# Forget-gate attention with the causal mask in the gate rows, a third logit block in another bank, rounded k squares, and low weights by adding transfers

## What was changed

1. **Mask.** `identr`, `caus` and the mask matmuls go. The forget row of a head is stored four times in memory, once for each block's length (1280 columns), and loaded whole into one buffer CB. POOL then sets -1e30 above the diagonal in the last 128 columns of each of the four pieces, with two selects (`causal_gpsimd`); DVE waits for them (`b_mask`).
2. **Banks.** The third block of logits goes to bank 2, the fourth to bank 4, for all heads but the last. The sums of squares of the next head and the values product (now in the order of blocks 2, 0, 1, 3) wait until the block in bank 2 has been read.
3. **k squares.** For heads 1 to 14 the squares of k are split like those of q: ACT writes SQHI[1], POOL makes SQLO[1] with two more instructions, and the sum is two rounded matmuls.
4. **Low weights.** `summed` now also holds for the chunks of heads 1 to 15. ACT writes a negative high part, and POOL issues two adding transfers, first in its step, ahead of the mask and the squares.
5. q and k have one buffer each instead of two, the diagonals of the convolution layers lie in HT, and a tile of the second block lies in the convolution taps' place.

```diff
-            return i == 0 and n == 1 or any(f < i < f + KE + (KE // 2 if n == 0 else 0) or i == f + KE + KE // 2 + 1 for f in FIRST_A)
+            return i == 0 and n == 1 or i in HEAD_CHUNK[1:] or any(f < i < f + KE + (KE // 2 if n == 0 else 0) or i == f + KE + KE // 2 + 1 for f in FIRST_A)
...
         def scores_tensor(pe, h):
...
             for i in range(NB):
-                b, n = banks[4 + i % 2], (i + 1) * P
-                if i >= 2:
-                    pe.wait_ge(b_ttr, h, i - 2)
...
+                if i == 0:
+                    pe.wait_ge(*((b_ttr, h - 1, 3) if h else (b_ft,)))
+                elif i == 1:
+                    pe.wait_ge(*((b_ttr, h - 1, 1) if h else (b_e8,)))
+                elif i == 2:
+                    pe.wait_ge(*((b_var, h, 0) if h < 15 else (b_ttr, h, 0)))
                 else:
-                    pe.wait_ge(b_ft)
-                pe.mm(b[:, 0:n], QN[s][:, i * P:(i + 1) * P], KN[s][:, 0:n], True, False)
-                pe.mm(b[:, i * P:n], identr[:, :], caus[:, :], False, True).then_inc(b_s, h, i)
+                    pe.wait_ge(b_ttr, h, 0 if h < 15 else 1)
+                pe.mm(logit_bank(h, i), QN[:, i * P:(i + 1) * P], KN[:, 0:(i + 1) * P], True, True).then_inc(b_s, h, i)
+
+        def logit_bank(h, i):
+            return banks[((4, 5, 2, 4) if h < 15 else (4, 5, 4, 5))[i]][:, 0:(i + 1) * P]
...
         def statistics_tensor(pe, h):
...
+            if h:
+                pe.wait_ge(b_ttr, h - 1, 2)
...
-            pe.mm(banks[7][:, :], ones[:, :], SQS[1], True, True).then_inc(b_stat, h, 1)
+            if h in WHOLE:
+                pe.mm(banks[7][:, :], ones[:, :], SQS[1], True, True).then_inc(b_stat, h, 1)
+            else:
+                pe.wait_ge(b_sqlo, h, 1, 1)
+                pe.mm(banks[7][:, :], onesr[:, :], SQHI[1], True, False)
+                pe.mm(banks[7][:, :], onesr[:, :], SQLO[1], False, True).then_inc(b_stat, h, 1)
...
+        def forget_rows_gpsimd(pool, h):
+            pool.wait_ge(b_negc_out, NB - 1)
+            pool.dma(CB, bass.AP(negc_rows.tensor, h * 1280, [[0, P], [1, 1280]])).then_inc(b_cb, h, by=16)
+
+        def causal_gpsimd(pool, h):
+            pool.wait_ge(b_cb, h)
+            for n, (first, step) in enumerate(((384, 384), (1024, P))):
+                blocks = CB[:, first:first + 2 * step].rearrange("p (b c) -> p b c", c=step)[:, :, 0:P]
+                pool.select(blocks, ALU.is_ge, NEG, [[0, 2], [-1, P]], 1).then_inc(b_mask, h, n)
+
+        def square_low_gpsimd(pool, h, half):
+            pool.wait_ge(b_raw, h, half)
+            if h:
+                pool.wait_ge(b_stat, h - 1, half)
+                if half == 0 or h - 1 not in WHOLE:
+                    pool.wait_ge(b_sqlo, h - 1, half, 1)
+            pool.tt(SQS[half], RAW[half], RAW[half], ALU.mult).then_inc(b_sqlo, h, half, 0)
+            pool.wait_ge(b_sqlo, h, half, 0)
+            pool.tt(SQLO[half], SQS[half], SQHI[half], ALU.subtract).then_inc(b_sqlo, h, half, 1)
...
+            forget_rows_gpsimd(pool, 0)
             for h in range(16):
-                pool.wait_ge(b_negc_out)
-                if h >= 2:
-                    pool.wait_ge(b_ttr, h - 2, 3)
-                pool.dma(CB[h % 2], bass.AP(negc_rows.tensor, h * T, [[0, P], [1, T]])).then_inc(b_cb[h % 2], h, by=16)
                 split_lo(pool, HEAD_CHUNK[h] + 1)
-                pool.wait_ge(b_raw, h, 0)
                 if h:
-                    pool.wait_ge(b_stat, h - 1, 0)
-                    pool.wait_ge(b_sqlo, h - 1, 1)
-                pool.tt(SQS[0], RAW[0], RAW[0], ALU.mult).then_inc(b_sqlo, h, 0)
-                pool.wait_ge(b_sqlo, h, 0)
-                pool.tt(SQLO, SQS[0], SQHI, ALU.subtract).then_inc(b_sqlo, h, 1)
+                    causal_gpsimd(pool, h - 1)
+                square_low_gpsimd(pool, h, 0)
+                if h < 15:
+                    if h:
+                        square_low_gpsimd(pool, h, 1)
+                        pool.wait_ge(b_ttr, h - 1, 3)
+                        forget_rows_gpsimd(pool, h)
                 if h in (3, 7, 11):
                     split_lo(pool, V_CHUNK[(h + 1) // 4] + 1)
                     split_lo(pool, V_CHUNK[(h + 1) // 4] + 2)
             for k in range(2):
                 part_low(pool, 1, k, BZ[k])
+            pool.wait_ge(b_ttr, 14, 3)
+            forget_rows_gpsimd(pool, 15)
+            causal_gpsimd(pool, 15)
```

More of the change, by code:

```diff
@@ L327, in halves @@
             return [t[:, 0, :], t[:, 1, :]] if kind == "out" else [t[:, :, 0:256], t[:, :, 256:512]]
+        V_CHUNK = [FIRST_B + 9 + 6 * g for g in range(4)]
+        HEAD_CHUNK = [FIRST_B + 9 + 6 * (h // 4) + 2 + h % 4 for h in range(16)]
         w_landed = [sig("w_landed0"), sig("w_landed1")]
@@ L842, in build_program @@
         REST = DGS[1]
-        DIAG = [ar(A0 + 8 * T + i * P, P) for i in range(5)]
+        DIAG = [HT[:, i * P:(i + 1) * P] for i in range(5)]
         MV, MRS = ST[:, 384:392], ST[:, 392:396]
@@ L1369, in build_program @@
         B1 = 29 * T + 1280
[L1370 to L1379, removed]
+        RAW = [ar(B1 + i * T) for i in range(2)]
+        QN, KN = ar(B1 + 2 * T), ar(B1 + 3 * T)
+        CB, C_OFF = ar(B1 + 4 * T, 1280), [1152, 896, 512, 0]
+        WHOLE = (0, 15)
+        NEGC = ar(B1 + 7 * T)
+        E8, BY2 = RB2, [RB, ar(B1 + 6 * T + 256)]
+        LF, FB = ar(B1 + 8 * T, 64), ar(B1 + 8 * T + 64, 16)
+        BF, BAB, BEX, BMN = (ar(B1 + 8 * T + 80 + 64 * n, 64) for n in range(4))
+        TRI, FT = RAW[0], KN[0:16, :]
+        SQHI, SQLO = ([MR[:, (2 * n + i) * T:(2 * n + i + 1) * T] for i in range(2)] for n in range(2))
+        negc_rows = nc.dram_tensor("negc_rows", (16, 1280), F32).ap()
         def values_tensor(pe, g):
             for part in range(2):
-                for tb in range(NB):
+                for tb in (2, 0, 1, 3):
                     if part == 0:
@@ L1586, in logits_vector @@
                     dve.wait_ge(b_t, h - 1, i)
-                dve.ttr(BP[i], banks[4 + i % 2][:, 0:n], CB[h % 2][:, 0:n], -1.0, 3e38, ALU.add, ALU.min,
+                dve.ttr(BP[i], logit_bank(h, i), CB[:, C_OFF[i]:C_OFF[i] + n], -1.0, 3e38, ALU.add, ALU.min,
                         small(1, "b_max", h, i)).then_inc(b_ttr, h, i)
@@ L1644, in values_scalar @@
             split_hi(act, V_CHUNK[g] + 2)
-            for tb in (0, 2):
+            for tb in (2, 0):
                 act.wait_ge(b_v, g, 1, tb)
@@ L1687, in layer_b_scalar @@
                         act.wait_ge(b_stat, h - 1, 0)
-                    act.act(SQHI, banks[0][:, :], ACT.Square).then_inc(b_sq, h, 0)
+                    act.act(SQHI[0], banks[0][:, :], ACT.Square).then_inc(b_sq, h, 0)
                 if h >= 2:
@@ L1695, in layer_b_scalar @@
                         act.wait_ge(b_stat, h - 1, 1)
-                    act.act(SQS[1], banks[1][:, :], ACT.Square).then_inc(b_sq, h, 1)
+                    act.act(SQS[1] if h in WHOLE else SQHI[1], banks[1][:, :], ACT.Square).then_inc(b_sq, h, 1)
                 if h >= 2:
@@ L1901, in build_program @@
         SPT = [take(1280) for _ in range(2)]
-        SETS = [[[take((i + 1) * P) for i in range(NB)] for _ in range(2)]]
+        SETS = [[[take((i + 1) * P) for i in range(NB)], [take((i + 1) * P) for i in range(3)] + [CW[:, 0:T]]]]
         taken[0] = over
```

52 lines of the change are left out of this document (20 added, 32 removed).

## The computation

```python
def forgetting_attention_mixer(h, w_in, f_bias, q_norm_g, k_norm_g, w_out):
    proj = h @ w_in
    q, k, v, z, f_logit = jnp.split(
        proj, [D_INNER, 2 * D_INNER, 3 * D_INNER, 4 * D_INNER], axis=-1)
    q = rms_norm(q.reshape(b, s_len, FOX_HEADS, FOX_HEAD_DIM), q_norm_g)
    k = rms_norm(k.reshape(b, s_len, FOX_HEADS, FOX_HEAD_DIM), k_norm_g)
    log_f = jax.nn.log_sigmoid((f_logit + f_bias).astype(jnp.float32))
    c = jnp.cumsum(log_f, axis=1).transpose(0, 2, 1)
    # logits[t, s] = q_t.k_s / sqrt(Dh) + c[t] - c[s] for s <= t, else -inf
    # o = softmax(logits) @ v, in blocks of 128 queries
    return (o * jax.nn.silu(z)) @ w_out
```

## Where the time went without the edit

| | |
|---|---|
| median of 3 runs | 2593.09 us (2592.34 to 2593.69) |
| profiled execution | 2595.1 us |
| its span | 2593.4 us |
| TensorE busy | 98% |
| DVE, ACT, POOL busy | 58%, 47%, 58% |
| mean granted TensorE clock | 0.995 |

### Profiler output for the unedited kernel

One profiled execution on the slowest core, in us unless ns is written; L12 is line 12 of the kernel. 1 busy time (PEld: TensorE's weight loads), 2 busy tenths in 40 slices (PEclk: granted clock), 3 DMA queues, 4 the chain that ended last, 5 costly groups with the idle time before them and its releaser, 6 DMA issues.

```text
span 2593.4 us, 31658 instructions
## 1 busy us (share of the span) xinstructions
PE 2550.9 (98%) x12033; PEld 2053.5 (79%) x12033; DVE 1508.7 (58%) x2432; ACT 1230.6 (47%) x1942; POOL 1515.2 (58%) x935
## 2 busy tenths in 40 slices
PE   8999999999999999999999999999999999999998
PEld 6777787877777787888888877878876778788887
DVE  6999764165585714444450799976498743532202
ACT  5887644254564623222232588764335553422322
POOL 3999666444444366444455399966535547644653
PEclk9999999999999999999999999999999999999999
DMA  7775432222212122222222677543322142222221
GB/s 198 176 178 141 123 113 86 101 74 90 78 61 82 49 98 97 95 95 95 96 94 97 135 181 174 144 114 112 124 91 86 67 142 98 82 98 98 98 98 65
DMA packets 64275, 280.30 MB, mean 108 GB/s; under 512 B 7259, under 2 KB 7435, under 8 KB 50556
## 3 DMA queue, kind: packets, MB, share of 16 engines
q1 hardware_dynamic: 49308, 225.11, 25.3%
q0 software_dynamic: 14816, 53.16, 9.9%
HBM read 229.93 MB, written 5.84 MB: 91 GB/s over the span
## 4 chain that ended last, share of the span: by engine, by line
PE 82%; DVE 12%; ACT 3%; issue 2%; DMA 1%; POOL 1%; DVEq 0%; SPq 0%; POOLq 0%; ACTq 0%
PE ps L64 80%; DVE AR L81 4%; DVE AR L73 2%; DVE ps L81 2%; PE ps L67 2%; DVE HL L81 1%; ACT L70 1%; ACT AR L70 1%; ACT HT L70 1%; DVE X L73 1%; POOL AR L73 0%; DMA WR<-in_weights 0%; DMA AR<-in_x 0%; DVE SM L73 0%; DVE ST L97 0%
## 5 line engine op out<-in xcount | busy, mean ns | idle before, releaser
L73 POOL TENSOR_TENSOR WL<-WR,WH 128x1024 fp32r<-128x1024 f32 x324 | 819.1, 2549 | 759.0 <-ACT WH L70 759.0
L64 PE MATMUL ps<-HH,WH 128*128 128x512 f32 x3080 | 1223.7, 398 | 4.4 <-ACT HH L70 1.2
L64 PE MATMUL ps<-HL,WH 128*128 128x512 f32 x3080 | 1192.1, 390 | 1.3 <-DVE HL L81 1.3
L64 PE MATMUL ps<-HH,WL 128*128 128x512 f32 x3080 | 1094.5, 390 | 2.7 <-DMA WL<-WR 2.6
L64 PEld LDWEIGHTS ps<-HH,WH 128*128 128x128 f32 x3080 | 578.2, 188 | 147.7 <-issue 15.7
L64 PEld LDWEIGHTS ps<-HL,WH 128*128 128x128 f32 x3080 | 578.6, 188 | 126.5 <-issue 7.7
L64 PEld LDWEIGHTS ps<-HH,WL 128*128 128x128 f32 x3080 | 578.0, 188 | 124.7 <-DMA WL<-WR 3.7
L70 ACT ACTIVATE WH<-WR 128x1024 fp32r<-128x1024 f32 (+1 forms) x405 | 409.2, 1047 | 491.9 <-PE ps L64 446.9
L81 DVE SCALAR_TENSOR_TENSOR ps<-AR,VEC,ps 128x512 f32<-128x512 f32 x654 | 454.4, 750 | 16.1 <-ACT ps L70 9.0
L73 POOL TENSOR_TENSOR AR<-AR 128x512 f32<-128x512 f32 x200 | 308.6, 1858 | 14.3 <-ACT AR L70 7.1
L70 ACT ACTIVATE AR<-ps 128x512 f32<-128x512 f32 (+3 forms) x265 | 132.0, 522 | 264.6 <-PE ps L64 168.4
(11 more groups left out here) (178 smaller groups left out, 2139.5 us busy)
## 6 DMA issues: line engine op xcount, KB each, us to landing
WR<-in_weights SPq DMA_DIRECT2D x106, 1024.0 KB, 4.8
WR<-in_weights SPq DMA_DIRECT2D x194, 512.0 KB, 4.6
WL<-WR POOLq DMA_DIRECT2D x81, 512.0 KB, 5.7
AR<-negc_rows POOLq DMA_DIRECT2D x16, 256.0 KB, 3.5
gate_rows<-WR SPq DMA_DIRECT2D x14, 256.0 KB, 2.0
AR<-gate_rows SPq DMA_DIRECT2D x14, 256.0 KB, 3.5
AR<-in_x SPq DMA_DIRECT2D x2, 1024.0 KB, 5.9
AR<-bias_by_distance POOLq DMA_DIRECT2D x1, 2048.0 KB, 10.2
```

What stands on the lines that cost most here:

```text
L64: return Op(None if self.e is None else self.e.matmul(o, l, r, start=first, stop=last, skip_group_check=True))
L73: return Op(None if self.e is None else self.e.tensor_tensor(o, a, b, op))
```

## Forecast, written ahead of the run

TensorE, busy 98% of the span, was taken as the bound; gains over 15 head intervals plus the tail summed to 25.2 us, taking the 2593.1 us median to 2567.9 us, range 2562 to 2582.

## On the chip

The edit saved 0.9% of the run time.

The change makes the kernel faster: 2570.44 us, median of four runs (2568.04 to 2571.78), against 2593.39 for the kernel before in runs beside it; the ratio is 0.991, 95% interval 0.9898 to 0.9923. The forecast was 2567.9 us. The profiled execution took 2571.78 us, with a span of 2570.0, against the 2593.4 of before.

What follows compares the result with a forecast made beforehand.

Steps and rivals of the forecast that it cites:

- Heads 1 and 2: First intervals of the attention loop: head 1 gains 3.0 us, ending at POOL's chain; head 2 gains 2.7.
- Mask: Four mask matmuls leave each head's scores on TensorE: 0.12 to 0.16 us each, 0.55 a head, all on the path.
- Third block in bank 2: TensorE's hole before the third score, waiting until bank 4 is read, goes: 0.43 us a head.
- hole of q and k: TensorE's wait before the first score goes as DVE no longer stands still for POOL: 0.45 us in six ordinary heads.
- k squares: One fp32 matmul in k's sum becomes two rounded ones in 14 heads: 0.40 us a head.
- Heads 3, 7, 11 and 15: Heads where POOL still splits the next chunk and q and k set the pace: only mask and bank gain, 0.98 each.
- Tail: Latency chain behind the last head's sums until 908 us: the masks in it give 0.5 us.
- POOL's chain: POOL's issues, selects and squares in a head end at 16.9 us, needed at 17.85: 0.9 us to spare.
- Rival 1: k squares come late from POOL in 11 heads, up to 1.45 us each: about 2575 us expected; chance 0.18.
- Rival 2: DVE still stands still for POOL's selects or issues, so the q, k hole stays: 2573 us; chance 0.09.
- Rival 3: Low weights land late for a head's first product, making the kernel slower, 2607 or 2616 us; chance 0.06.
- Rival 4: Something behind 908 us, a projection load or clock fall, gives the gain back: 2590 us; chance 0.07.

Runs made afterwards that it cites:

- the dummy masks: Changed kernel with a rounded 128-column matmul of ones put back behind each score, where the mask matmul stood: 2577.26 us, ratio 0.9935.
- the fills: Changed kernel with two or four fills of unused columns on POOL between selects and squares of each head: 2571.53 us with two, 2573.87 us with four.
- the best version: Changed kernel with adding transfers also for chunks behind heads 3, 7, 11, 15, and k squares of head 1 whole: 2562.35 us, ratio 0.988.

## Looking back

### Why the prediction was right, and where it was not

**The time** of 2567.9 lies 2.5 us under the measured 2570.4; the sum of 25.2 became 22.95 by the medians. The interval of ordinary heads is 1.89 us shorter (forecast 1.83), that of heads 4, 8 and 12 1.51 (1.38), of heads 1 and 2 together 5.84 (5.7). That several totals come out nearly right while their terms don't is in part luck, as the next points show.

**Heads 1 and 2**, 3.0 and 2.7: 4.10 and 1.74. POOL's last square of head 1 was forecast for 16.9 us after the first sums and came at 16.95. But TensorE begins q's sum without it, at 15.41, and waits 0.78 us between the two sums, which falls into the next interval. This is the one new wait over 0.5 us that the forecast named as a sign of being wrong; it came in one head, and in no ordinary one. Part of the 5.84 is no gain of the change's own: the trace of before has TensorE at its lower clock for 3.4 us from 548.6 on, and the kernel with bank 2 alone, which has the same wait ahead of it (2.44 us), doesn't.

**Mask**, 0.55 a head on the path: 0.44. The 0.12 to 0.16 per mask from the differences of starts were too high; a rounded 128-column matmul behind a score costs 0.11. "All on the path" held only because the other parts free the path.

**Third block in bank 2**, 0.43, and **hole of q and k**, 0.45: together forecast at 0.88, by the estimate above about 1.03. This is the step with the wrong cause. The hole for q and k was DVE being late, and so was 0.35 us of the one before the third score; the adding transfers close the first and most of the second. What the bank gives on top is the time in which bank 4 is read, which shows once no mask fills it. The adding transfers, forecast at 0.45, are worth 0.86 alone; the bank, forecast at 0.43, is worth 0.51 alone and 0.33 on top of the rest. That DVE stood still for POOL was right, and is shown by its rows (2.78 and 2.88 us became 0.69 and 0.68). What the forecast left out is that DVE's copies and its first reading of logits stand behind the same late chain.

**k squares**, 0.40: 0.42. This gain depends on the adding transfers, which the sum did not say: without them POOL's last square for k is 1.6 us late and the kernel is no faster than before.

**Heads 3, 7, 11 and 15**, 0.98 each: 0.58. The step that failed is "mask and bank" counted in full on a path that the normalisation sets. The selects, which the forecast had free, stand right beside it there:

```profile
672.43 1.67 POOL L90 TENSOR_SCALAR_AFFINE_SELECT AR<-AR 128x256 f32<-128x256 f32 x2
```

```profile
673.05 0.78 DVE L81 SCALAR_TENSOR_TENSOR AR<-AR,DG 128x512 f32<-128x512 f32 x1
673.76 0.89 DVE L81 SCALAR_TENSOR_TENSOR AR<-AR,VEC 128x512 f32<-128x512 f32 x1
```

```profile
675.47 2.06 PE L64 MATMUL ps<-AR 128*128 128x128 f32 x7 [0.98 <-DVE AR L81]
```

The two DVE instructions take 0.78 and 0.89 us instead of 0.69 and 0.75, and q and k come 0.28 us later after the sums than before. Of these 0.28, 0.23 are the two longer instructions. With the 0.11 too much in the mask that is 0.39 of the missing 0.40. TensorE's wait of 0.98 us in the last row is what the version with adding transfers for all these chunks takes away; it makes each of these intervals 1.3 us shorter.

**Tail**, 0.5: nothing. Among the traces without a clock fall in that stretch, the two kernels that still have masks (the bank alone, the adding transfers alone) take 20.9 us, and four without them 20.8 to 21.0. With the dummy masks it is 21.2, so up to 0.2 us may be theirs. What hides them there was not looked into.

**POOL's chain**, 0.9 us to spare: 1.47. Of the two selects in the row of 1.12 us the first took 0.77 and the second 0.40, instead of 0.45 each; but the first starts already at 745.59, while the second issue lasts until 745.88. That issue ends at t = 10.8, as forecast, and the 0.4 us of waits that were added behind it did not come about: the selects are done at 11.6 instead of 12.1, and the last square at 16.4 instead of 16.9. Rival 1 did not come about, and the fills show that it would have needed more than 0.9 us of bad luck.

**Rival 2**, DVE standing still for selects or issues, came about in a weak form: in heads 3, 7, 11 and 15 the selects lengthen two of DVE's two-input instructions by 0.09 and 0.14 us, in ordinary heads one by 0.1. **Rival 3**, transfers late: tile WL from 500 to 905 us answers to the earlier trace rows.

```profile
L115 POOL DMA_DIRECT2D WL<-WR x30: 840/857/902, 525.4 to 837.5; - x30
...
DMA to landing us min/median/max: 4.5/5.3/6.8
```

At most 6.8 us, where there was room for 10.4; and the issues begin while DVE works with two inputs, as the 0.69 us beside the 0.86 us above show. Nothing shows that descriptors were held back. **Rival 4**, a gain that does not reach the end, did not come about: what follows the attention stage is 1.7 us shorter, not longer, and that is the clock's doing (last section), as are the 2.4 us that were lost ahead of the first head.

### What to carry to other kernels

A hole in the bound engine's rows is charged to the wait that ended it, and two holes in a row may have one cause: follow the engine that is waited for back to where it last idled, and ask whether it was early or late, before counting both. Costs that are hidden in such a hole (here masks) and gains that need another part of the change (here rounded squares, which need POOL free) can't be read off singly; the sum over a whole head may be right with wrong terms, and only parts taken out and put in alone show it. When one engine's rows stretch to four times their length beside another engine's, move that other work away first: alone it brought 0.86 us a head, as much as masks and k squares together, and without it the rest of the change brought nothing.

### What was unexpected of the hardware

**A one-input instruction on POOL also costs DVE something, and is slowed itself.** In the trace of before, 128 columns took 0.29 us. A select on 256 columns took 0.40 us beside DVE's copy out of a bank, 0.77 beside the last normalisation instruction and an issue of POOL's own (which of the two held it up wasn't separated), and 0.85 us in heads 3, 7, 11 and 15 beside the normalisation, whose instructions take 0.78 and 0.89 us there. In the ordinary head, too, the instruction beside it takes 0.80 us and not 0.69, but there an issue stands beside it as well:

```profile
745.29 0.80 DVE L81 SCALAR_TENSOR_TENSOR AR<-AR 128x512 f32<-128x512 f32 x1
```

Against the 2.8 us that DVE takes beside a two-input instruction of POOL it is little, but in four heads it lay on the path.

**TensorE's clock fell early in some runs, and the code had not changed there.** Rows of 406 to 412 us, in the change and in the best version (all columns as in the earlier trace rows):

```profile
406.00:412.00 6.00, 5.75 (x25) 4.46 (x24) 4.54 (x5) 0.60 (x2) 5.92 (x6) 0.72 0.05 4
```

```profile
406.00:412.00 6.00, 6.00 (x32) 5.07 (x32) 5.01 (x7) 0.20 (x1) 5.67 (x5) 1.00 0.05 4
```

In the profiled execution of the change the granted clock went to the lower level, 1.2 GHz, at 94.4 and at 408.4 us, for 3.4 us each; matmuls on 512 columns there start 0.43 us apart instead of 0.23. In the kernel before and in the best version it stayed at 2.4 GHz in both places. The first fall comes 1.4 us after the end of a wait of 3.26 us for a low-weights transfer of the first layer:

```profile
93.03 2.66 PE L64 MATMUL ps<-HH,WL 128*128 128x512 f32 x8 [3.26 <-DMA WL<-WR]
```

The length of this wait does not decide it. It was 2.58 us in before and 2.98 in the best version, with no fall behind it, and 1.86 us in the change with the old banks, where the clock fell at 93.1 us. Nor does the kernel: the version with adding transfers behind all heads was traced twice. One trace has falls at 407.6, 868.4 and 1404.2 us, the last of 6.8 us; the other at 92.5 us, of 6.8 us, 409.9 and 1406.6 us, and none in the tail of attention. That tail took 22.1 us in the first and 20.8 in the second.

The other stretches outside the loop follow the falls too. Where a trace has no early fall, the first head's sums start at 531.3 to 531.7 us; with one, at 532.5 to 532.7; with two, at 532.7 to 535.4. What follows the attention stage takes 1683.9 to 1684.1 us in the eight traces in which the fall near 1400 to 1433 us lasts 3.4 us, and 1685.6 to 1685.7 in the six, before among them, in which it lasts 6.8. That is the whole of the 1.7 us by which the change is shorter there. The change loses some 2 us ahead of the first head by its two early falls; before, in its turn, has one inside the loop. Short of the last one, with which each span ends, the falls come to 13.6 us in either profiled execution, so the 23.4 us between the spans are not made larger or smaller by them, as far as one fall costs what another does. The other three executions of the change, which have no trace, were granted 0.998, 0.997 and 0.996 of the full clock on average and took 2568.04, 2569.81 and 2571.07 us, in that order; the profiled one, at 0.996, took 2571.78. What sets off a fall in one execution and not in another stays open.
